# The big SBUF tensors change places with the small ones

**Trace summary.** The page is one execution under the profiler, slowest core; times in us unless marked ns, Lnnn a source line. Parts: engine busy times, 40 slices in busy tenths (PEclk is TensorE's granted clock), DMA queues, the critical chain, the costliest instruction groups (busy, mean ns, idle before and its releaser), DMA issues. The chain is left out here.

```text
span 802.7 us, 10644 instructions
## 1 busy us (share of the span) xinstructions
PE 735.8 (92%) x3359; PEld 606.0 (75%) x3360; DVE 599.8 (75%) x823; ACT 383.7 (48%) x339; POOL 197.1 (25%) x74
## 2 busy tenths in 40 slices
PE   2589999999999999999999389999999999999983
PEld 2468888866888888887788268888888888888862
DVE  3772343766476666758466798999999999999976
ACT  5533433332323141324134266777777777777613
POOL 1000000400100000000052111445555554445552
PEclk9689999999999999999997589999999999999996
DMA  8797330431355573817462628599999999999652
GB/s 319 258 363 243 105 131 1 157 105 53 107 181 190 167 246 114 304 58 270 172 233 86 220 79 319 211 360 411 356 354 376 356 359 391 364 384 368 255 220 105
DMA packets 105075, 187.66 MB, mean 234 GB/s; under 512 B 6927, under 2 KB 49999, under 8 KB 104540
## 3 DMA queue, kind: packets, MB, share of 16 engines
q1 hardware_dynamic: 98652, 177.77, 61.0%
q0 software_dynamic: 4784, 7.95, 2.7%
q10 hardware_dynamic: 1616, 1.65, 0.6%
HBM read 180.47 MB, written 16.25 MB: 245 GB/s over the span
## 5 line engine op out<-in xcount | busy, mean ns | idle before, releaser
L747 DVE TENSOR_TENSOR wsplit<-raw,wsplit 128x2048 fp32r<-128x2048 f32 x132 | 299.2, 2286 | 78.9 <-ACT wsplit L521 53.5
L684 ACT ACTIVATE wsplit<-raw 128x2048 fp32r<-128x2048 f32 x96 | 184.0, 1920 | 73.2 <-PE ps L1323 73.2
L469 POOL DMA_INDIRECT expert_rows<-work,dest_now x15 | 108.2, 7211 | 113.4 <-DVE work L1227 113.4
L1321 PE MATMUL ps<-wsplit,hgT 128*128 128x512 f32 x272 | 109.2, 401 | 5.0 <-DVE hgT L1146 5.0
L1322 PE MATMUL ps<-wsplit,hgT 128*128 128x512 f32 x272 | 107.1, 394 | 0.0
L1323 PE MATMUL ps<-wsplit,hgT 128*128 128x512 f32 x272 | 107.0, 394 | 0.0
L1321 PE MATMUL ps<-hT,wsplit 128*128 128x512 f32 x256 | 101.0, 394 | 1.0 <-DVE mx L900 1.0
L1323 PE MATMUL ps<-hT,wsplit 128*128 128x512 f32 x256 | 99.6, 389 | 0.0
L1322 PE MATMUL ps<-hT,wsplit 128*128 128x512 f32 x256 | 99.6, 389 | 0.0
L799 DVE SCALAR_TENSOR_TENSOR raw<-raw,c_silu 128x256 f32 (+1 forms) x128 | 62.0, 484 | 13.3 <-DMA raw<-in_w_ada 9.3
L1321 PEld LDWEIGHTS ps<-wsplit,hgT 128*128 128x128 f32 x272 | 51.8, 191 | 16.0 <-DVE hgT L1146 5.7
(11 more groups left out here) (241 smaller groups left out, 1210.5 us busy)
## 6 DMA issues: line engine op xcount, KB each, us to landing
raw<-in_w_exp_gate SPq DMA_DIRECT2D x32, 1024.0 KB
raw<-in_w_exp_up SPq DMA_DIRECT2D x32, 1024.0 KB
raw<-in_w_exp_down SPq DMA_DIRECT2D x32, 1024.0 KB
raw<-in_w_ada SPq DMA_DIRECT2D x24, 1024.0 KB
raw<-in_w_in SPq DMA_DIRECT2D x20, 1024.0 KB
expert_rows<-tmp SPq DMA_DIRECT2D x4, 1024.0 KB, 12.2
raw<-in_w_branch_a SPq DMA_DIRECT2D x4, 1024.0 KB
raw<-in_w_branch_b SPq DMA_DIRECT2D x4, 1024.0 KB
```

What stands on the lines that cost most here:

```text
L469: g.indirect_dma_start(out=y_dram, out_offset=bass.IndirectOffsetOnAxis(ap=dest_now[:, 0:1], axis=0), in_=y, in_offset=None, bounds_check= ...
L684: A_(wsplit[:, c, 0, :], raw[:, c, :], ACT.Copy).then_inc(hi_ready, 1)
L747: V.tensor_tensor(wsplit[:, n, 1, :], raw[:, slot, :], wsplit[:, n, 0, :].bitcast(F32), ALU.subtract).then_inc(lo_ready, 1)
L1321: nc.tensor.matmul(out, w_hi, m_hi_, start=first, stop=False)
```

**Old kernel.**

| | before |
|---|---|
| median of three executions | 804.54 us |
| the profiled execution, its time | 804.46 us |
| the profiled execution, its span | 802.7 us |
| TensorE matmul busy | 735.8 us, 92% |
| VectorE busy | 599.8 us, 75% |
| ScalarE busy | 383.7 us, 48% |
| GpSimd busy | 197.1 us, 25% |
| moved by DMA | 187.66 MB in 105075 packets, 234 GB/s over the span |

**Computes.**

```python
mod = silu(c) @ w_ada + b_ada                 # [1, 6*1024], split in six
h = modulate(rmsnorm(x, norm_mix_g), sh_m, sc_m)
z_sgu, z_pool, z_gate = split(h @ w_in)       # w_in: [1024, 5*1024]
y_a = spatial_gating(gelu(z_sgu), ...)
y_b = multiscale_pool(z_pool, ...)
gate_a, gate_b = split(sigmoid(z_gate))
x = x + g_m * ((gate_a * (y_a @ w_branch_a) + gate_b * (y_b @ w_branch_b)) @ w_out)
hf = modulate(rmsnorm(x, norm_ffn_g), sh_f, sc_f)
x = x + g_f * grouped_moe(hf, router_w, router_bias, w_exp_gate, w_exp_up, w_exp_down)
return rmsnorm(x, final_norm_g)
```

**Modification.** The order in which the SBUF tensors are declared, and with it their places in each partition. Before, `ident`, `ones`, `before` (512 bytes per partition each) and `signal` (384) come first, then `raw` and `wsplit`. After, `raw`, `wsplit`, `mx` and `tmp` come first, then the small tensors, and `hT` with what it overlays comes last. No instruction, shape, wait or queue is changed.

```diff
         ps = ctx.enter_context(nc.psum_tensor("ps", [P, 8, 512], F32))
+        raw = sb("raw", [P, RING, CH])
+        wsplit = sb("wsplit", [P, RING, 2, CH], F32R)
+        mx = sb("mx", [P, NT * D])
+        tmp = sb("tmp", [P, 2 * D])
         ident = sb("ident", [P, P])
         ones = sb("ones", [P, P])
         before = sb("before", [P, P])
-        signal = sb("signal", [1, RING, E])
-        raw = sb("raw", [P, RING, CH])
-        wsplit = sb("wsplit", [P, RING, 2, CH], F32R)
-
-        with nc.sbuf_tensor("hT", [P, 2, ND, SEQ], F32R) as hT:
-            pass
-        hgT = sb("hgT", [P, 2, ND, P], F32R)
-        aT = sb("aT", [P, 2, NF, P], F32R)
-        with nc.sbuf_tensor("below_tail", [P, 3 * D], F32), nc.sbuf_tensor("tail_sel", [P, 2, SEQ], F32R) as tail_sel:
-            pass
-        with nc.sbuf_tensor("below_sel", [P, 3 * D], F32), nc.sbuf_tensor("sel", [P, NT, P], F32R) as sel:
-            pass
-        work = sb("work", [P, 5 * D])
-        mx = sb("mx", [P, NT * D])
-        tmp = sb("tmp", [P, 2 * D])
         iota1 = sb("iota1", [P, P])
...
         tail_tok = sb("tail_tok", [P, 2])
+        signal = sb("signal", [1, RING, E])
         iota_i = sb("iota_i", [P, P], I32)
         tok_i = sb("tok_i", [P, NT], I32)
         tok_f = sb("tok_f", [P, NT])
+
+        with nc.sbuf_tensor("hT", [P, 2, ND, SEQ], F32R) as hT:
+            pass
+        hgT = sb("hgT", [P, 2, ND, P], F32R)
+        aT = sb("aT", [P, 2, NF, P], F32R)
+        with nc.sbuf_tensor("below_tail", [P, 3 * D], F32), nc.sbuf_tensor("tail_sel", [P, 2, SEQ], F32R) as tail_sel:
+            pass
+        with nc.sbuf_tensor("below_sel", [P, 3 * D], F32), nc.sbuf_tensor("sel", [P, NT, P], F32R) as sel:
+            pass
+        work = sb("work", [P, 5 * D])
```

**Outcome.** Run time went up by 0.75%.

The change made the kernel slower: 811.32 us (median of five executions, 810.52 to 813.09) against 805.02 us beside it, a ratio of 1.0075 with a 95% interval of 1.0062 to 1.0088. The profiled execution, one beside these five, took 810.4 us; its span was 808.6 us against 802.7 us before, so 5.9 us are there to be found in the traces.

The account below looks back on a forecast made before the run. TensorE was taken to bound the expert loop, busy for all 250.00 us, so only the first 80 us could gain: perhaps about 1 us, very little of it seen, 804.54 - 0.5 = 804.0 us, 8 in 10 between 800.0 and 806.0.

Parts of the forecast that it names:

- The addresses: Start of the SBUF partition: large tensors 128 bytes past a multiple of 256 before, `raw`, `wsplit`, `mx`, `tmp` on 8 KB multiples after.
- The split of packets that was to be saved: First 80 us: transfers a tenth faster, 6.6 us less DMA, about half on the path, 801.2 us; chance about a quarter.
- Unchanged instruction durations: All engines: operands stay contiguous with the same relative offsets, so instructions take as long as before; no change in time.
- Half a microsecond gained by faster transfers at the start: First 80 us: transfers 5% faster might give about 1 us; likeliest very little seen, 0.5 us off 804.54 us.
- TensorE sets the pace of the expert loop: Expert loop: TensorE busy for all of 250.00 us at clock 1.00, so any gain in transfers disappears there.
- The way to slower: Expert loop: TensorE's reads depend on place, 1% on 250 us, giving 807 us; slower in all had chance 0.13.
- The 411 ns: Matmul rows before the change: 411 ns with `hT` moving against 389 ns, taken as a possible hint that place matters.

**Why the prediction was wrong.**

Forecast were 804.0 us, a range of 800 to 806 us and, at 0.55, no difference beyond 0.2%. The kernel took 811.32 us. The main cause is the start of `hT`, 64 bytes past a multiple of 128 after the change and on a multiple of 1024 before it: a round of 48 products with `hT` as moving operand (the one that has the 512 columns of a product) and a chunk of weights from `wsplit` as stationary one takes 11.20 us in place of 10.88 us, and 16 such rounds cost 5.1 of the 5.9 us by which the two profiled spans differ. Shown by three runs: 64 unused bytes ahead of `hT` in the changed kernel brought 806.02 us and rounds of 10.88 us; the kernel before with 64 bytes put ahead of `hT` took 813.98 us; and the starts of the change modulo 512, rebuilt with `hT` at its old place, took 811.27 us.

- **The addresses were taken the wrong way round.** The prediction laid the tensors end to end from byte 0 and had the large ones 128 bytes past a multiple of 256 before and on multiples of 8 KB after. In the compiled program 16512 bytes lie ahead of the first tensor: `raw`, `wsplit` and `hT` were on multiples of 1024 before, and off them after. The split of packets that was to be saved was in fact brought in: the main DMA queue was busy for 499.7 us after the change against 489.6 us before, 2% longer for the same bytes. By itself that cost nothing that shows: with only `signal` moved, which puts every large tensor 128 past 256, the queue was busy for 498.7 us and the kernel took 805.79 us, which cannot be told from 805.1 us.
- **"Unchanged instruction durations" failed, and is the step that cost the forecast: slower products were put at nothing.** It was argued from operands that remain contiguous and keep their relative offsets. Contiguous they are, but `hT` moved against `wsplit` by a distance that is no multiple of 128, and the products with `hT` moving came to follow each other 6.7 ns later.
- **Half a microsecond gained by faster transfers at the start: did not come.** In the two stretches of 40 us they moved 289 and 304 GB/s before and after. TensorE was 1.0 us ahead at 87 us, but mostly by its clock, which was granted at 0.87 and 0.96 in these stretches against 0.83 and 0.91; it was idle for 28.0 us in them against 28.2 us.
- **TensorE sets the pace of the expert loop: right**, and the same fact made a loss visible. TensorE was busy for all of 250 us, before and after, so a slower product goes into the end time undiminished. That better-placed transfers would gain nothing there was not tried, since the change placed them worse.
- **The way to slower was named, for 807 us, but hung on a row that does not show it.** The 411 ns in the trace before was given as `hT` moving; in that row `hT` is stationary and a chunk of weights moves. Its mean is higher than 389 ns by the clock and not by the place: from 33 to 39 us, at a granted clock of 0.50 (1.2 GHz), these products took 626 ns, and from 390 to 425 us, at 1.00 (2.4 GHz), 389 ns. The heading over those rows ahead of the prediction repeats the mistake. The row with `hT` moving had 394 ns, and 389 ns in the other two passes: no hint at all. The 1%, 2.5 us on the 250 us of the loop, was too much there (0.05 us on each of 17 rounds with `hgT` stationary, 0.9 us) and left out the first half, where 5.1 us were lost.

A fixed price for `hT` 64 bytes off, which the first trace after suggested, fell too. A round with `hT` moving cost 0.32 us more with `wsplit` 128 past 256 but 0.13 us with `wsplit` on a multiple of 256; putting the chunks of the changed kernel on multiples of 256 confirmed it, with 11.01 us for that round and, against it, 0.26 us more instead of 0.05 us for each round with `hgT` stationary, 815.09 us in all.

**What to carry to other kernels.**

Where TensorE sets the pace, a declaration is part of the schedule: look up the byte at which each streamed operand starts, with what lies ahead of the first tensor and the rounding of small ones counted in, and keep moving and stationary operands on multiples of 128 bytes, at the same start modulo 256: all three layouts without a loss had both (both operands on multiples of 256, or both 128 past). An unused tensor of 64 bytes ahead of `hT` was worth 5 us in the changed kernel, and 32 bytes ahead of it cost the kernel before 12 us. Declare the large tensors together, ahead of small odd-sized ones or behind a gap that restores the start, and compare the pitch (from start to start) of the same products in two timelines: it shows 7 ns that busy shares (92% both times) hide.

**What the runs showed that was not expected.**

- The price depends on the starts of both operands. With the chunks of weights in `wsplit` 128 past 256, `hT` 64 past 256 cost 6.7 ns a product as moving operand, and `hgT` at the same start 1.0 ns as stationary one (0.05 us / 48). With chunks on 256 it was the other way: 2.7 ns moving (0.13 / 48) and 5.4 to 5.8 ns stationary. In these four cases the dear one is that in which the moving operand starts 192 bytes past the stationary one modulo 256, and the cheap one that with 64. With `hT` and `hgT` 32 past and the chunks on 256, where the distance is 32 for the one and 224 for the other, both were dear: 6.7 ns moving (0.32 / 48) and 5.4 ns stationary (0.26 / 48). In the layouts without a loss it is 0. So the runs do not tell whether a start off 128 bytes or the distance between the two starts sets the price: both operands 64 past, or one on 256 and the other 128 past, were not run. What in SBUF stands behind it stays open.
- The Trainium skill, "SBUF — State Buffer", section "Who interferes with whom", gives the moving operand and the weight load two independent read ports. In these runs the pitch of one product depended on the starts of both (a round with `hT` moving took 11.20 or 11.01 us by the start of the stationary `wsplit` alone), so for starts off 128 bytes the measurement decides.
- Starts 128 past 256 for both operands cost TensorE nothing (rounds of 10.88 us), and with `hT` mostly above 192 KB but on a multiple of 128 they took 10.88 us too.
